# The order of the gate and up products in the feed-forward of a two-block transformer

## The diff under test

In `up`, each half now does the 512-column products of all four banks in a row and then the 256-column products of all four banks. Only the first half of a stage's first `up` and the last half of its last `up` keep the order of before. In VectorE's loop, the low part of the first half's weights moves ahead of the first two evictions.

```diff
--- before.py
+++ after.py
@@ -541,22 +541,32 @@
             (sa, sb), sd = UP, DN
             b = [ffn_use(blk, f, s) for s in range(SLOTS)]
 
-            def up(i, first=False):
+            def block(n, s, half, low):
+
+                bank, col = BLOCKS[n]
+                for k in range(4):
+                    kt, w = 4 * half + k, slice(k * 512 + col, k * 512 + col + P)
+                    if low:
+                        mm = pe.matmul(bank[:, 0:SEQ], wl[s][:, w], xhl[:, kt, 0, :], start=False, stop=kt == KT - 1, skip_group_check=True)
+                    else:
+                        mm = pe.matmul(bank[:], wh[s][:, w], xhl[:, kt, :, :], start=kt == 0, stop=False, skip_group_check=True)
+                if half == 1 and low and n < 3:
+                    mm.then_inc(block_done, 1)
+                return mm
+
+            def up(i, first=False, last=False):
                 for half, s, before in ((0, sa, b[sa] - 1), (1, sb, b[sb])):
                     pe.wait_ge(low_done[s], use(blk, s, lay, before + 1) + i)
-                    for n, (bank, col) in enumerate(BLOCKS):
-                        if half == 0 and first and n == 2:
-                            pe.wait_ge(hid_done, at(lay, 2, f + 1))
-                        if half == 0 and not first:
-                            pe.wait_ge(block_out, at(lay, 8 * (FSTEPS - 1), 4 * (FSTEPS - 1) * f + n - 7) + i * 4)
-                        for k in range(4):
-                            kt, w = 4 * half + k, slice(k * 512 + col, k * 512 + col + P)
-                            pe.matmul(bank[:], wh[s][:, w], xhl[:, kt, :, :], start=kt == 0, stop=False, skip_group_check=True)
-                        for k in range(4):
-                            kt, w = 4 * half + k, slice(k * 512 + col, k * 512 + col + P)
-                            mm = pe.matmul(bank[:, 0:SEQ], wl[s][:, w], xhl[:, kt, 0, :], start=False, stop=kt == KT - 1, skip_group_check=True)
-                        if half == 1 and n < 3:
-                            mm.then_inc(block_done, 1)
+                    single = first if half == 0 else last
+                    for group in ((0,), (1,), (2,), (3,)) if single else (range(4),):
+                        for n in group:
+                            if half == 0 and first and n == 2:
+                                pe.wait_ge(hid_done, at(lay, 2, f + 1))
+                            if half == 0 and not first:
+                                pe.wait_ge(block_out, at(lay, 8 * (FSTEPS - 1), 4 * (FSTEPS - 1) * f + n - 7) + i * 4)
+                            block(n, s, half, False)
+                        for n in group:
+                            mm = block(n, s, half, True)
                         if half == 0 and first and n == 0:
                             pe.wait_ge(fdiag_done, at(lay, 2, f + 1))
                             pe.wait_ge(sums_set, 1)
@@ -597,7 +607,7 @@
                 mm.then_inc(slot_used[sd], 1)
 
             last = FSTEPS - 1
-            up(last)
+            up(last, last=True)
             for k in range(2):
                 down(last - 1, k, sd, False, False, tiles=(0,))
             down(last - 1, 0, sd, False, False, tiles=(1,))
@@ -726,8 +736,8 @@
             low(sd, 1)
             dve.wait_ge(frow_out, at(lay, 2, f + 1))
             with dve.Fori(1, FSTEPS - 1) as i:
+                low(sa, i)
                 hidden(i, 0)
-                low(sa, i)
                 hidden(i, 1)
                 low(sb, i + 1)
                 low_part(i)
```

## What the kernel has to compute

```python
D_MODEL = 1024; SEQ = 256; DEPTH = 2; FFN_DIM = 2816

def swiglu(x, wg, wu, wd):                       # first block
    return (jax.nn.silu(x @ wg) * (x @ wu)) @ wd

def swiglu_2(h, w_in, w_out):                    # second block
    a, b = jnp.split(h @ w_in, 2, axis=-1)
    return (jax.nn.silu(a) * b) @ w_out

x = x + 0.5 * rms_norm(swiglu(rms_norm(x, g_pre), wg, wu, wd), g_post)
x = x + hybrid_mixer(...)
x = x + 0.5 * rms_norm(swiglu(rms_norm(x, g_pre), wg, wu, wd), g_post)
```

## Where the time went without the edit

| what | value |
|---|---|
| time, median of 3 (lowest to highest) | 2751.54 us (2751.35 to 2751.83) |
| the profiled execution: its own time, its span | 2751.08 us, 2749.3 us |
| TensorE matmul busy | 2740.8 us, 100% of the span |
| TensorE weight loads busy | 2338.2 us, 85% |
| VectorE busy | 1982.6 us, 72% |
| ScalarE busy | 1452.7 us, 53% |
| TensorE's share of the chain that ended last | 92% |
| granted TensorE clock, mean | 1.00 of full speed |

### One profiled run, no edit

The page is one execution under the profiler, slowest core; times in us unless marked ns, Lnnn a source line. Parts: engine busy times, 40 slices in busy tenths (PEclk is TensorE's granted clock), DMA queues, the critical chain, the costliest instruction groups (busy, mean ns, idle before and its releaser), DMA issues.

```text
span 2749.3 us, 39492 instructions
## 1 busy us (share of the span) xinstructions
PE 2740.8 (100%) x14396; PEld 2338.2 (85%) x14396; DVE 1982.6 (72%) x2588; ACT 1452.7 (53%) x2050; POOL 159.8 (6%) x97
## 2 busy tenths in 40 slices
PE   9999999999999999999999999999999999999999
PEld 8888888888888888888888888888888888888888
DVE  6776857777776756777776779567777767976676
ACT  5456656445446555545445657554454465665543
POOL 0000000000000000000000221000000012210000
PEclk9999999999999999999999999999999999999999
DMA  7555445655565445555555444445555654454553
GB/s 233 186 196 178 133 160 168 201 194 183 194 202 172 136 154 181 178 186 186 194 191 209 154 137 154 153 159 193 186 181 191 216 184 138 138 168 138 177 191 136
DMA packets 315281, 481.92 MB, mean 175 GB/s; under 512 B 15392, under 2 KB 196128, under 8 KB 314912
## 3 DMA queue, kind: packets, MB, share of 16 engines
q1 hardware_dynamic: 314880, 480.30, 52.8%
q10 hardware_dynamic: 288, 0.07, 0.0%
HBM read 479.26 MB, written 1.05 MB: 175 GB/s over the span
## 4 chain that ended last, share of the span: by engine, by line
PE 92%; DVE 5%; ACT 2%; POOL 1%; issue 0%; DVEq 0%; ACTq 0%; POOLq 0%
PE bank L359 46%; PE bank L554 22%; PE bank L557 11%; PE bank L464 4%; PE bank L1584 2%; PE bank L896 2%; DVE w_low L331 1%; PE bank L916 1%; PE bank L378 1%; PE bank L1651 0%; POOL w_low L347 0%; POOL w_low L350 0%; DVE x_res L825 0%; PE bank L1617 0%; ACT w_high L326 0%
## 5 line engine op out<-in xcount | busy, mean ns | idle before, releaser
L331 DVE TENSOR_TENSOR w_low<-raw,w_high 128x2048 fp32r<-128x2048 f32 x435 | 1011.9, 2327 | 261.7 <-ACT w_high L326 261.2
L326 ACT ACTIVATE w_high<-raw 128x2048 fp32r<-128x2048 f32 x435 | 830.6, 1911 | 525.8 <-PE bank L359 260.5
L359 PE MATMUL bank<-w_high,xT_parts 128*128 128x512 f32 x2304 | 745.5, 396 | 1.5 <-DVE w_low L331 1.5
L554 PE MATMUL bank<-xT_parts,w_high 128*128 128x512 f32 x2560 | 699.1, 394 | 0.0
L359 PEld LDWEIGHTS bank<-w_high,xT_parts 128*128 128x128 f32 x2304 | 432.8, 188 | 90.7 <-issue 2.6
L554 PEld LDWEIGHTS bank<-xT_parts,w_high 128*128 128x128 f32 x2560 | 443.6, 189 | 64.0
L359 PE MATMUL bank<-w_low,xT_parts 128*128 128x512 f32 x1152 | 448.7, 389 | 0.0
L557 PEld LDWEIGHTS bank<-xT_parts,w_low 128*128 128x128 f32 x2560 | 392.4, 189 | 54.0
L557 PE MATMUL bank<-xT_parts,w_low 128*128 128x256 f32 x2560 | 406.7, 281 | 0.0
L638 ACT ACTIVATE siluT<-gateT 128x256 f32<-128x256 f32 x160 | 67.0, 418 | 390.7 <-DVE gateT L697 390.3
L359 PEld LDWEIGHTS bank<-w_low,xT_parts 128*128 128x128 f32 x1152 | 216.7, 188 | 42.0
(11 more groups left out here) (296 smaller groups left out, 2922.5 us busy)
## 6 DMA issues: line engine op xcount, KB each, us to landing
raw<-in_w_in SPq DMA_DIRECT2D x288, 512.0 KB, 4.6
raw<-in_ffn_w_in SPq DMA_DIRECT2D x176, 512.0 KB, 4.5
raw<-in_ffn_wd SPq DMA_DIRECT2D x88, 512.0 KB, 4.1
raw<-in_ffn_w_out SPq DMA_DIRECT2D x88, 512.0 KB, 4.0
raw<-in_ffn_wg SPq DMA_DIRECT2D x86, 512.0 KB, 3.9
raw<-in_ffn_wu SPq DMA_DIRECT2D x86, 512.0 KB, 4.9
raw<-in_w_out SPq DMA_DIRECT2D x32, 512.0 KB, 4.3
raw<-in_w_branch_a SPq DMA_DIRECT2D x16, 512.0 KB, 4.2
```

The source lines that it names most:

```text
L326: nc.scalar.activation(wh[slot][:], raw[slot][:], ACT.Copy).then_inc(high_done[slot], 1)
L331: nc.vector.tensor_tensor(wl[slot][:], raw[slot][:], wh[slot][:].bitcast(F32), ALU.subtract).then_inc(low_done[slot], 1)
L359: mm = pe.matmul(o[:, 0:n], x[:, rows], w[slot][:, col + j * n:col + (j + 1) * n], start=start and first, stop=stop and last)
L554: pe.matmul(bank[:], wh[s][:, w], xhl[:, kt, :, :], start=kt == 0, stop=False, skip_group_check=True)
```

## Measured

Run time stayed within half a per cent, down by 0.3%.

The changed kernel takes 2743.17 us (median of 8 runs, 2742.86 to 2743.83) against 2751.43 us before (8 runs, 2751.17 to 2751.83): 8.26 us less, a ratio of 0.997 with a 95% interval of 0.9961 to 0.998. The profiled execution took 2743.83 us, the longest of the eight, with a span of 2742.0 us, at a granted clock of 1.0, the level of 2.4 GHz, as before.

The account below looks back on a forecast made before the run. TensorE's products, end to end, were taken to set the time. Three turns saved 0.05 us a half, a slower narrow run gave back 0.025; 144 halves made 3.6 us less: 2748.2 us, between 2744.5 and 2751.5.

Parts of the forecast that it names:

- TensorE sets the time: Feed-forward step: its products run end to end, their number stays, so a gain comes only from a closer pace.
- VectorE stays off the path: Last bank's eviction due about 2.8 us into the next up, not 4.2; it ended 70.0, that up began 72.8.
- The low half was to fill VectorE's wait for the gate's bank: VectorE: gate evictions start 2.8 us later; the low half of 2.29 us fills that wait, so nothing is added.
- Each half of an `up` loses three turns: Each half keeps one of four narrow-to-wide turns, costing 0.015 to 0.02 us each; three save 3 x 0.017 = 0.05 us.
- A long narrow run goes at 0.119 us instead of 0.1175: Sixteen 256-column products in a row in a half, at 0.119 instead of 0.1175 us each, give back 0.025 us.
- about 0.025 us a half: Net saving per half of an up: 0.05 us from three turns less 0.025 us given back; 144 halves make 3.6 us.
- The sum put the down run at nothing: Down run, 24 products in 5.49 us: used for the 0.229 us wide pace, with no saving counted there.
- strongest way to a slower kernel: Long narrow runs limited by weight loads at 0.124 us, as in the mixer: 7.8 us more, 2759 us; slower by over 0.2%: 0.09.
- A fixed price of each turn: Experiments' theory A: every narrow-to-wide turn costs TensorE 0.019 us; one wide, one narrow by turns would take 2788 us.

## Looking back

### Why the prediction had the right cause and too small a size

The main cause of the measured 8.26 us: behind 256-column products TensorE starts the next few 512-column products late, and the change takes six of the eight turns from narrow (256 columns) to wide (512 columns) out of a step. A step is one `up`, in two halves, and the 24 wide products of the down projection; it went from 16.685 to 16.573 us. With the order of the products changed alone the kernel took 2743.13 us, with VectorE's order changed alone 2751.33 us, beside 2751.32 us. When the 256-column products were widened to 512, so that no turn was left, old and new order took 3011.9 and 3012.0 us.

- TensorE sets the time, the number of products stays, only the pace can gain: right. TensorE holds 92% of the chain before and after.
- VectorE stays off the path: right. The last bank's eviction ends 2.5 us before the next `up` begins, and the moved low half alone changed nothing that could be measured (ratio 1.0, 0.999 to 1.001). The low half was to fill VectorE's wait for the gate's bank, 2.14 us; that wait went, and VectorE stands 2.70 us ahead of the low half instead, for ScalarE.
- Each half of an `up` loses three turns, and these are worth 3 x 0.017 = 0.05 us: too small. The prediction compared four wide products in 0.93 us with 0.91 to 0.915 us, the upper one from the pace of the down run, 5.49 / 24 = 0.229 us, as if that were undisturbed. That run comes behind narrow products itself; without them it takes 5.44 us, 0.2267 a product. Four wide products behind a turn take 0.929 us and four in a run 0.907 us: 0.0225 us a turn, not 0.017.
- A long narrow run goes at 0.119 us instead of 0.1175 and gives back 0.025 us a half: right in kind, too large. The sixteen narrow products of a half took 1.9125 us instead of 4 x 0.4736 = 1.8944 us, so 0.018 us is given back.
- The step that failed is the difference of these two, "about 0.025 us a half": a small difference of two estimates read from pieces rounded to 0.01 us. It measured 0.047 us (first half 5.587 to 5.539 us, second 5.613 to 5.567 us). The 144 halves with a changed order make 6.8 us, not 3.6.
- The sum put the down run at nothing. The turn from the last narrow products to it stays, but the run went from 5.4845 to 5.4675 us; 72 of them make 1.2 us. Before, its first nine products were 44 ns late together, now five are 27 ns late: it looks as if lateness from the turns every four products was carried into it, which no run shows by itself. The two terms together are 8.0 of the 8.26 us; the rest was not traced.
- The prediction's strongest way to a slower kernel, a narrow pace of 0.124 us and 2759 us, did not come. The 5.95 us for 48 narrow products in the mixer held a start behind other work: the first two products of that run start 0.223 us apart, the others 0.120 us on average. A neighbouring run of 48 took 5.75 us in the kernel before, as its line in the chain shows, and the new runs of sixteen go at 1.91 / 16 = 0.119 us.

```profile
232.62 5.75 PE bank L896 x48
```

The forecast of 2748.2 us is itself 0.3 us above what its terms give, 2751.54 - 3.6 = 2747.9 us. The range reached down to 2744.5 us and missed by 1.3 us; a gain of over 0.2% had been given a chance of 0.23, and 0.3% was measured. What could have been read from the trace of before: four wide products in 0.93 us behind narrow ones against 0.91 us behind the down run is 0.02 us a turn, and the starts of single products give it to a nanosecond. With some 430 turns taken away, every 5 ns a turn is 2 us.

A fixed price of each turn is also refuted. With the wide and narrow products one by one (sixteen turns a half, four times as many) the kernel took 2759.51 us, 8.2 us more, where a fixed price asked for 36. Averaged over a step, a turn behind one narrow product costs 0.008 us, behind four 0.019, behind eight or sixteen 0.020. With eight and eight the kernel took 2746.1 us. What inside TensorE makes the wide products late is not settled: the records show when products and weight loads start, not what they wait for, and no run varied the weight loads by themselves.

### What to carry to other kernels

On a path that TensorE fills end to end, group products by their number of moving columns: in this kernel each return from narrow to wide cost about 20 ns, with four or more narrow products ahead of it, and grouping eight and eight already gave 5.2 of the 8.2 us. Grouping makes banks ready later and in a bunch, so look first whether the evicting engine has the slack; here it had 2.5 us, and its own order did not matter. Look for the price of a turn behind the place that you change as well: here a part of it stood in the next long run, whose own products were left as they were. When a gain is a small difference multiplied by hundreds, read the paces from the starts of single instructions, and take the undisturbed pace from a run that has nothing different ahead of it.

### What the runs showed of the hardware

The pace of fp32r products in unbroken runs was 226.7 ns for 512 columns and 120.0 ns for 256, at the granted clock of 1.00, start to start. The difference, 106.7 ns, is 256 columns at 2.4 GHz; 13.3 ns stand on top at either width, each product with its own weight load.

The Trainium skill, page "TensorE: Matmul & The Clock Gate", section "Back-to-back issue gap", gives N/2.4 + 2.5 ns for an isolated gap and about 131 ns at 512 columns as the pace of a sustained stream. This trace agrees with the slope of the first and not with its 2.5 ns; it differs from the second (226.7 ns measured), and the measurement decides for this kernel.

Not expected was that a product's distance to the next depends on what ran as many as nine products earlier (in the down run of the kernel before), and that the price saturates: behind one narrow product the next wide one is 9.6 ns late, behind eight as behind sixteen the next five are 27 ns late together.
